# Mean squares by whole 128-row products, and late transposes, norms' means, second evictions and last sums at another place in the order

**Profile.** The page is one execution under the profiler, slowest core; times in us unless marked ns, Lnnn a source line. Parts: engine busy times, 40 slices in busy tenths (PEclk is TensorE's granted clock), DMA queues, the critical chain, the costliest instruction groups (busy, mean ns, idle before and its releaser), DMA issues.

```text
span 2301.6 us, 32800 instructions
## 1 busy us (share of the span) xinstructions
PE 2270.7 (99%) x11080; PEld 1837.7 (80%) x11080; DVE 1333.8 (58%) x1913; ACT 884.7 (38%) x1376; POOL 255.7 (11%) x212
## 2 busy tenths in 40 slices
PE   8999999999999999999999999999999999999998
PEld 6776678888888888868888888887777788888886
DVE  5557756543434779965455445486665646454454
ACT  6675645442324521233332222244454333222222
POOL 2021101211010400004040000040000404000003
PEclk9999999999999999999999999999999999999999
DMA  4222223333334334412123333332211222333332
GB/s 143 64 65 61 68 82 95 113 96 101 91 101 123 115 90 118 122 55 74 56 80 95 98 93 101 91 97 65 64 56 56 82 65 82 101 91 99 98 95 83
DMA packets 395617, 202.80 MB, mean 88 GB/s; under 512 B 13792, under 2 KB 393200, under 8 KB 395520
## 3 DMA queue, kind: packets, MB, share of 16 engines
q1 hardware_dynamic: 394672, 199.34, 29.6%
q0 software_dynamic: 848, 2.16, 0.3%
HBM read 198.84 MB, written 2.10 MB: 87 GB/s over the span
## 4 chain that ended last, share of the span: by engine, by line
PE 85%; issue 6%; DVE 2%; ACT 2%; POOL 1%; DMA 1%; DVEq 1%; SPq 0%; POOLq 0%; ACTq 0%
PE bank L1785 23%; PE bank L1787 23%; PE bank L1786 23%; PE bank L2174 2%; PE bank L2166 2%; PE bank L1765 2%; PE bank L2194 1%; PE bank L2272 1%; PE bank L2249 1%; PE bank L2345 1%; PE bank L2381 1%; DVE m_w_lo L1125 1%; PE bank L2083 1%; PE bank L2085 1%; PE bank L2084 1%
## 5 line engine op out<-in xcount | busy, mean ns | idle before, releaser
L609 ACT ACTIVATE m_w_hi<-m_raw 128x1024 fp32r<-128x1024 f32 x332 | 351.5, 1059 | 883.0 <-PE bank L1787 849.4
L1785 PE MATMUL bank<-m_h_hi,m_w_hi 128*128 128x512 f32 x1504 | 606.4, 403 | 1.7 <-DVE m_w_lo L1205 0.7
L1787 PE MATMUL bank<-m_h_hi,m_w_lo 128*128 128x512 f32 x1504 | 586.9, 390 | 0.0
L1786 PE MATMUL bank<-m_h_lo,m_w_hi 128*128 128x512 f32 x1504 | 586.2, 390 | 0.0
L1125 DVE TENSOR_TENSOR m_w_lo<-m_raw,m_w_hi 128x1024 fp32r<-128x1024 f32 x332 | 440.6, 1327 | 91.3 <-ACT m_w_hi L609 86.1
L1785 PEld LDWEIGHTS bank<-m_h_hi,m_w_hi 128*128 128x128 f32 x1504 | 282.8, 188 | 65.8 <-issue 6.8
L1787 PEld LDWEIGHTS bank<-m_h_hi,m_w_lo 128*128 128x128 f32 x1504 | 282.3, 188 | 60.2
L1786 PEld LDWEIGHTS bank<-m_h_lo,m_w_hi 128*128 128x128 f32 x1504 | 282.9, 188 | 54.6 <-issue 1.4
L1785 PE MATMUL bank<-m_f_hi,m_w_hi 128*128 128x512 f32 x688 | 268.7, 391 | 0.2 <-DVE m_w_lo L1125 0.2
L1787 PE MATMUL bank<-m_f_hi,m_w_lo 128*128 128x512 f32 x688 | 267.8, 389 | 0.0
L1786 PE MATMUL bank<-m_f_lo,m_w_hi 128*128 128x512 f32 x688 | 267.7, 389 | 0.0
(11 more groups left out here) (393 smaller groups left out, 3041.0 us busy)
## 6 DMA issues: line engine op xcount, KB each, us to landing
m_raw<-in_ff_w SPq DMA_DIRECT2D x256, 256.0 KB, 2.9
m_raw<-in_conv_pw_w SPq DMA_DIRECT2D x48, 256.0 KB, 3.7
m_raw<-in_w_in SPq DMA_DIRECT2D x47, 256.0 KB, 3.2
m_raw<-in_w_ffn_gate SPq DMA_DIRECT2D x44, 256.0 KB, 3.1
m_raw<-in_w_ffn_up SPq DMA_DIRECT2D x44, 256.0 KB, 3.1
m_raw<-in_w_ffn_down SPq DMA_DIRECT2D x40, 256.0 KB, 2.8
m_raw<-in_w_gate SPq DMA_DIRECT2D x32, 256.0 KB, 3.0
m_mem_w<-in_mem_wk SPq DMA_DIRECT2D x32, 256.0 KB, 2.9
```

The lines of the kernel that those rows point to most:

```text
L609: act.activation(WH[:, v % 2], RAW[:, v % 2], ACT.Copy).then_inc(s.w_hi, 1)
L1785: pe.matmul(o, high[:, r, k, :], hi, start=start, stop=False)
L1786: pe.matmul(o, high[:, r, k, :], lo, start=False, stop=False)
L1787: last = pe.matmul(o, low[:, r, k, :], hi, start=False, stop=stop)
```

**Old kernel.**

- median of 3 runs: 2305.75 us (2305.66 to 2306.14)
- profiled execution, time / span: 2303.43 us / 2301.6 us
- mean granted TensorE clock: 0.998
- TensorE matmul busy: 2270.7 us, 99% of the span
- VectorE busy: 1333.8 us, 58%
- ScalarE busy: 884.7 us, 38%
- GpSimd busy: 255.7 us, 11%
- share of TensorE in the chain that ended last: 85%

**Reference program.**

```python
h = _rmsnorm(x, g_mix); proj = h @ w_in
# differential attention: q and k of each half are normed over their 64 values
q1 = _partial_rope(_rmsnorm(qh[..., :64], g_q)); q2 = _partial_rope(_rmsnorm(qh[..., 64:], g_q))
k1 = _partial_rope(_rmsnorm(kh[..., :64], g_k)); k2 = _partial_rope(_rmsnorm(kh[..., 64:], g_k))
o_b = _rmsnorm((softmax(q1 @ k1.T) - lam * softmax(q2 @ k2.T)) @ v, g_sub) * (1 - lambda_init)
...
x = x + merged @ w_out
x = x + (silu(h2 @ w_ffn_gate) * (h2 @ w_ffn_up)) @ w_ffn_down
...
for l in range(2):
    x = x + (conformer_conv(rmsnorm(x), ...) if l == 0 else fox_attention(rmsnorm(x), ...))
    x = x + memory_cross_attention(rmsnorm(x), rmsnorm(mem), ...)
    x = x + square(relu(rmsnorm(x) @ w1)) @ w2
return rmsnorm(x, final_norm_g)
```

**Patch.** In the differential-attention groups, two products of all 128 rows replace four of 64 rows; both mean squares now stand in the order of their rows, and ScalarE reads the second in one activation instead of two. The first transposes and products with v are hooked one term later, and two groups are written as a loop on TensorE. The mean of a norm comes one term later in its unit (two in the second memory attention). Where a stream is evicted ahead, a tile's gain is made after the next tile's eviction. In the last norm four of the eight products and both late turns stand ahead of the products with the last square, which has a semaphore of its own. The semaphores of three memsets are merged into one. HALF_MEAN is a 128 by 128 constant that was loaded whole before.

```diff
...
@@ -767,12 +766,9 @@
 
             def da_pieces(n, prev):
                 def roots():
-                    act.wait_ge(s.da_ms, n * 2 + 1)
-                    act.activation(RSD[0][:], SBK[0][:], ACT.Ln, bias=EPSC)
-                    act.wait_ge(s.da_ms, n * 2 + 2)
-                    for r in (0, 64):
-                        o = 64 - r
-                        act.activation(RSD[1][r:r + 64, :], SBK[1][o:o + 64, :], ACT.Ln, bias=EPSC[o:o + 64, :])
+                    for t in range(2):
+                        act.wait_ge(s.da_ms, n * 2 + (t + 1))
+                        act.activation(RSD[t][:], SBK[t][:], ACT.Ln, bias=EPSC)
                     act.drain()
                     for t in range(2):
                         act.activation(RSD[t][:], RSD[t][:], ACT.Exp, scale=-0.5).then_inc(s.da_rs, 1)
...
@@ -1028,7 +1024,7 @@
                             step(None, [left_rows] if j == 6 else [])
                         act.activation(ST[:, 36:37], EPSC, ACT.Sqrt)
                         act.wait_ge(s.x_final, finals[0] + KD)
-                        act.activation(LAST_SQ[:], X[:, KD - 1, :], ACT.Square).then_inc(s.sumsq, 1)
+                        act.activation(LAST_SQ[:], X[:, KD - 1, :], ACT.Square).then_inc(s.last_sq, 1)
 
             def left_rows():
 
...
@@ -1438,7 +1434,9 @@
                 if ahead:
                     for m in range(4):
                         step(residual(m, final, bias, gains, base), bank=third if m == 2 else None, split_done=m < 2)
-                        gained(m, gains, base)
+                        if m > 0:
+                            gained(m - 1, gains, base)
+                    gained(3, gains, base)
                 with U.loop(dve, 2 if ahead else 4, 2) as i:
                     for j in range(2):
                         m = i * 2 + (4 + j if ahead else j)
...
@@ -1814,7 +1812,7 @@
 
             lows = [0]
 
-            def first_unit(hi, lo, gains=1, hook=NORM_HOOK):
+            def first_unit(hi, lo, gains=1, hook=2.5):
 
 
                 base = lows[0]
...
@@ -1985,11 +1983,7 @@
                         pe.wait_ge(s.da_sq, n * 2 + (t + 1))
                         if t == 0 and isinstance(n, int) and n == 0:
                             pe.wait_ge(s.sb_sum, PAIRS * 6)
-                        for r in (0, 64):
-                            o = (r, 64 - r)[t]
-                            last = pe.matmul(SBK[t][o:o + 64, :], HALF_MEAN[r:r + 64, r:r + 64], SQD[r:r + 64, t, :],
-                                             start=True, stop=True)
-                        last.then_inc(s.da_ms, 1)
+                        pe.matmul(SBK[t][:], HALF_MEAN[:], SQD[:, t, :], start=True, stop=True).then_inc(s.da_ms, 1)
                     return f
 
                 def sc(b):
...
@@ -2008,8 +2002,8 @@
                     return f
 
                 mine = {0.5: [bd(0), bd(1)], 6: [sc(0)], 6.5: [sc(1)], 8.5: [sc(2)],
-                        9.5: [vt], 10.5: [sc(3)], 11.5: [da_tr(n, 0)], 12.5: [da_av(n, 0), da_tr(n, 1)],
-                        13.5: [da_av(n, 1)], 14: [da_tr(n, 2)]}
+                        9.5: [vt], 10.5: [sc(3)], 11.5: [da_tr(n, 0)], 13: [da_av(n, 0), da_tr(n, 1)],
+                        14: [da_av(n, 1)], 14.5: [da_tr(n, 2)]}
                 return merged_hooks(mine, da_late(prev)) if prev is not None else mine
 
             lows[0] += KD
...
@@ -2031,8 +2025,8 @@
             for p in range(PAIRS):
                 group([plain()] * 4, sb_hooks(p, p - 1 if p > 0 else None))
             group([plain()] * 4, merged_hooks(da_hooks(0, None), sb_late(PAIRS - 1)))
-            for n in range(1, PAIRS - 1):
-                group([plain()] * 4, da_hooks(n, n - 1))
+            with U.loop(pe, PAIRS - 2, 4) as i:
+                group([plain()] * 4, da_hooks(i + 1, i))
             group([plain()] * 4, da_hooks(PAIRS - 1, PAIRS - 2))
             group([plain()] * 4, da_late(PAIRS - 1))
 
...
@@ -2279,7 +2273,7 @@
                         f + 3.5: [av(0), tr(1)], f + 4.5: [av(1), tr(2)], f + 5.5: [av(2), tr(3)], f + 6.5: [av(3)]}
 
             def memory_attention(layer):
-                first_unit(HH, HL, hook=(2.5, 2)[layer])
+                first_unit(HH, HL, hook=3)
                 hooks = {}
                 for n in range(3):
                     hooks |= memory_hooks(layer, n, 8 * n + 4)
...
@@ -2397,13 +2391,16 @@
                 hooks = {h * 0.75: fs for h, fs in fox_hooks(FOX_PAIRS - 1, FOX_PAIRS - 2).items()}
                 square_behind(FOH, FOL, s.fx_out, 0, hooks, 7, FOX_HOME, SBK[0],
                               (s.fx_exp, FOX_PAIRS * 8 - 3))
+            pe.wait_ge(s.sumsq, norms[0] + 1)
+            for b in range(QB):
+                pe.matmul(TR[:, b:b + 1], ACC[:, b * P:(b + 1) * P], MEAN[:, 0:1], start=(b == 0), stop=False)
             turned_y(6)()
-            pe.wait_ge(s.sumsq, norms[0] + 2)
+            turned_y(7)()
+            pe.wait_ge(s.last_sq, 1)
             for b in range(QB):
-                pe.matmul(TR[:, b:b + 1], ACC[:, b * P:(b + 1) * P], MEAN[:, 0:1], start=True, stop=False)
-                last = pe.matmul(TR[:, b:b + 1], LAST_SQ[:, b * P:(b + 1) * P], MEAN[:, 0:1], start=False, stop=True)
+                last = pe.matmul(TR[:, b:b + 1], LAST_SQ[:, b * P:(b + 1) * P], MEAN[:, 0:1], start=False,
+                                 stop=(b == QB - 1))
             last.then_inc(s.y_ms, 1)
-            turned_y(7)()
             assert U.n == TOTAL, (U.n, TOTAL)
```

More of the change, by code:

```diff
@@ L26 @@
 PE_TAPS_LAST = 14
-NORM_HOOK = 2
 EPS = 1e-6
@@ L407, in _ @@
                 unit(w_in, P + (3 + j) * SBW)
-            sp.wait_ge(s.da_zero, 2)
+            sp.wait_ge(s.zeroed, 2)
             da_turned(0, 0)
@@ L573, in _ @@
             for turned in (QR, KR):
-                pool.memset(turned[:], 0.0).then_inc(s.da_zero, 1)
+                pool.memset(turned[:], 0.0).then_inc(s.zeroed, 1)
             da_cosines(0)
@@ L595, in _ @@
                     pool.dma_start(SEL[:].bitcast(U16), A["heads"].rearrange("p (h m) -> p h m", m=P)).then_inc(s.sel_in, 16)
-                    pool.memset(LFT[:], 0.0).then_inc(s.fg_zero, 1)
+                    pool.memset(LFT[:], 0.0).then_inc(s.zeroed, 1)
         @block.scalar
@@ L1668, in forget_rows @@
                     dve.wait_ge(s.fg_turned, 1)
-                    dve.wait_ge(s.fg_zero, 1)
+                    dve.wait_ge(s.zeroed, 3)
                     logs = TR[:, 0:QB * FOX_HEADS].rearrange("p (a b e) -> p a b e", b=FOX_PAIRS, e=2)
```

**Forecast.** TensorE, busy for 99% of the span, was taken as the bound. The terms 2.8 + 0.5 - 3.2 - 2.4 - 2.2 - 0.7 = -5.2 us gave about 2300.5 us; predicted 2300.4 us, range 2296.8 to 2304.0.

**Outcome.** New time over old: 0.9959, so close to no change.

| | before | after |
|---|---|---|
| median | 2305.74 us (6 runs, 2304.43 to 2306.14) | 2295.80 us (6 runs, 2295.55 to 2296.49) |
| profiled execution, time / span | 2303.43 / 2301.6 us | 2295.57 / 2293.8 us |
| TensorE matmul busy | 2270.7 us | 2270.3 us |
| ScalarE busy | 884.7 us | 880.9 us |
| VectorE busy | 1333.8 us | 1338.0 us |

The kernel became 9.94 us faster, a ratio of 0.9959 with a 95% interval of 0.9948 to 0.9969. 2300.4 us had been forecast, with a range down to 2296.8 us. TensorE's busy time hardly moved, so the gain lies in gaps between its matmuls and behind its last unit. The two profiled spans differ by only 7.8 us; of the other two microseconds the experiments trace 1.6 us to a fall of TensorE's clock that the profiled execution of the kernel before happens not to have.

A forecast was written before the change was run, and what follows sets the result against it.

The forecast's parts named there:

- Evictions: Three TensorE waits for a bank VectorE's residual frees (2.8 us): second eviction before the first tile's gain saves 2.2 us.
- Differential attention: Four differential-attention groups: 2.8 us and 0.5 us of added cost against 3.2 us of removed waits, together 0.1 us slower.
- the whole products: Mean squares in the four differential-attention groups: eight 128-row products take 7.2 us against 4.4 us, costing about 2.8 us.
- the loop: Two differential-attention groups written as a loop on TensorE: may add 0.5 us.
- the later hooks: Attention products one term later: most of TensorE's 3.9 us in five waits for ScalarE's copy goes, 3.2 us saved.
- Norms' means: Six norm mean products waiting for GpSimd's last sum: one term more in front covers the wait, 2.4 us saved.
- the forecast's own rival: Waits only move to the next releaser and whole products cost 4.5 us: 2310.8 us; slower by over 0.2%, chance 0.07.
- The end: Last norm: four products and the transposes go in front of or beside the last square, ending about 0.7 us earlier.

**Why the prediction was right on the direction and wrong on the size.**

The change made the kernel 9.94 us faster (ratio 0.9959, 0.9948 to 0.9969); 5.3 us had been forecast, and the 2295.80 us lie below the range of 2296.8 to 2304.0 us. The two profiled spans differ by 7.8 us. The largest single cause is the order of evictions and gains on VectorE: with it alone the kernel took 2299.81 us against 2305.43 us, 5.6 us less, of which 2.9 us are shorter gaps of TensorE and 1.6 us are the size of a fall of the clock that no longer comes; 1.1 us were not traced.

The medians of the parts don't add up. The later hooks alone took 3.7 us off, the eviction order alone 5.6, the norms' means alone 2.4 and the new end alone 2.3 us, 13.9 us together with only the whole products' 0.8 us against it, where the change as a whole gave 9.9 us. The executions of the kernel before form two groups some 2 us apart, and its median lies in the upper one; a part that brings the median down to the lower group shows those 2 us beside its own gain. So the terms are judged here by the starts of the same matmuls in the traces.

- Evictions, forecast 2.2 us: the gaps gave 0.7 + 1.5 + 0.7 us, 2.9 us, near the forecast. What failed is that the gap was priced by its length alone. Behind the forgetting attention TensorE stood for 1.99 us before the change and stands for 0.50 us after it, and for 0.50 us too with the eviction order alone (1783.76 to 1784.26 us). After the long gap the granted clock fell to 1.2 GHz for about 3 us in part of the executions, which cost 1.6 us. The trace of the kernel before, from which the forecast was made, is an execution without the fall (2303.43 us, when the median is 2305.74 us); its time below the median was the one sign of it that could be read. With the old order put back at this one place in the kernel after, the median rose by 2.3 us and the executions spread from 2297.1 to 2299.3 us again. The Trainium skill, page "TensorE: Matmul & The Clock Gate", section "What's actually happening", says that a monitor of TensorE's activity gates the clock and runs free of the kernel's start, so that the moment of a change differs from run to run; the traces agree, as the same gap of 1.99 us was followed by a fall to a granted 0.50 in three traces and by none (1.00) in three others.
- Differential attention, forecast 2.8 us of cost for the whole products, 0.5 us for the loop and 3.2 us of gain from the later hooks, together 0.1 us slower: the stage became 2.3 us shorter. The later hooks alone gave 2.3 us and left 2.0 of the 3.9 us of waits, so that term was 0.9 us too large. The price of the whole products was right as a busy time (7.5 us instead of 4.4 us) and wrong as a term of the sum. With the whole products alone the stage was within about 0.1 us of before, as the waits for ScalarE behind them fell from 3.9 to 2.5 us: TensorE's added time was spent ahead of waits for another engine. The step that failed, and the largest error of all: that a section both adds work to TensorE and has it wait for ScalarE was in the rows, and the two were added as if they stood apart. The loop was not tried alone; no run gives its forecast 0.5 us, and the parts leave nothing for it.
- Norms' means, forecast 2.4 us: about 0.5 us were kept. With this part alone the six waits for GpSimd's sum (1.9 us) went, but those for the low part of the weights rose from 0.9 to 1.7 us and that for the forget gate's logarithm from 0.2 to 0.8 us, and by 1954 us the lead was 0.3 to 0.4 us. The step that failed booked every removed wait as a gain. What happened instead was the forecast's own rival, waits that move to the next releaser, and in these sizes it held for this term only.
- The end, forecast 0.7 us: 2.1 us. Two steps failed. First, the 0.7 us don't follow from the forecast's own figures: of the 3.82 us from the end of the last square to the scaled rows, four products of 1.7 us stay and behind them the 0.6 us of square root and reciprocal (2285.50 to 2286.09 us in the kernel after), so 1.5 us go. Second, these durations were taken from rows at the lower clock as if they were the work's own: four products 1.7 us, the transposes 0.97 us. Behind TensorE's wait of 1.71 us for the last square the granted clock had fallen to 0.50 (1.2 GHz) after four products. At the full clock the four that stay take 1.07 us, which is the other 0.6 us, and all eight in the old order 1.8 us. From the last unit's last matmul to the scaled rows it was 6.32 us in the kernel before with the fall, 5.09 us in a kernel with the same order at the end and no fall before the rows (the one with only the norms' means moved), and 4.20 us in the kernel after, where products and transposes fill the wait for the square and the clock stays at 1.00. So the order itself gives 0.9 us and the clock 1.2 us of the gain in this pair; that 0.9 us is near the forecast's 0.7 us is luck.

The errors of the terms are 2.4 us (attention), 0.7 us (evictions), -1.9 us (norms) and 1.4 us (end), 2.6 us too little in all, which takes the forecast 5.2 us to the 7.8 us between the spans. The fall behind the forgetting attention, 1.6 us in part of the executions, lies between these and the 9.9 us between the medians. The half microsecond that is left is within the scatter of executions, to which the place of the fall at the end adds, and was not traced further. Nor was why the hooks alone moved the median by 3.7 us when their stage became 2.3 us shorter.

**What to carry to other kernels.**

Where the engine that bounds a kernel waits for another one inside a stage, don't add its new work to the sum before asking whether it stands ahead of such a wait; and don't book a removed wait as a gain before looking at what becomes ready next. A gap of TensorE has a second price, the clock behind it: look at the granted clock of the very stretch from which a duration is taken, and when a kernel's executions fall into two groups, look at the clock behind the longest gaps of TensorE in more than one profiled execution, as one may not show the fall. And don't add up medians of single edits when the executions form groups: each can hold the step between them. Giving the bank free first and doing the eviction's follow-up work one tile later is a cheap way to shorten such gaps.

**What the runs showed of the hardware.**

- In three of six traces the granted clock fell from 1.00 to 0.50 within 1.3 us after a gap of 1.99 us in an otherwise full stream, and came back after about 3 us; in the other three it did not fall. Matmuls of 128x512 followed each other every 0.43 us instead of 0.23 us meanwhile. Behind a wait of 1.71 us at the end of the kernel it fell too, after two products of one column in one kernel, after four in another, and in a third, with the same instructions there, only behind the eight products and the transposes.
- Four 64-row fp32 products of 512 columns on four different quarters of the array were busy for 1.09 us together, and two of 128 rows for 1.88 us; the matmul behind them started 1.0 us and 1.3 us after the first of them, so that one 128-row product took about 0.65 us and four 64-row ones 1.0 us. The Trainium skill, page "TensorE: Matmul & The Clock Gate", section "Part 3: Packing small matmuls — row/col tiling", says that small matmuls on different tiles run at the same time; these rows agree.
- A one-column fp32 product of 128 rows starts 0.22 to 0.26 us after the one ahead of it at the full clock, and 0.43 us at the lower one. Its row shows 0.36 and 0.57 us.
